# Column halves of the down and output projections on alternating bank sets, and the normed rows transposed by DMA, in an eight-core hybrid encoder layer

**Trace summary.** How to read it: one execution, slowest core, us unless ns; L and a number is a source line. 1 busy time by engine, 2 the same in 40 slices (tenths; PEclk the granted TensorE clock), 3 DMA queues, 4 the chain that set the end, 5 groups by cost and what they waited for, 6 DMA issues and landing times.

```text
span 3896.7 us, 49721 instructions; the slowest of 8 cores (3868.8 to 3896.7 us)
## 1 busy us (share of the span) xinstructions
PE 3335.5 (86%) x17326; PEld 1539.7 (40%) x17326; DVE 1102.4 (28%) x2580; ACT 1015.2 (26%) x1638; POOL 521.3 (13%) x415
## 2 busy tenths in 40 slices
PE   0139976879999998999989998999899998999976
PEld 0124433334444443444444444444344444444433
DVE  0212223432323223322332223322332233232221
ACT  0012112422242125122432224212512243222320
POOL 1111000100021002200210012000220021002200
PEclk9759976789989999999999999999899999999888
DMA  9999999975524443444434442444244443444223
GB/s 152 144 206 192 196 209 197 149 206 194 179 76 130 141 144 121 130 146 140 142 110 139 146 173 87 130 141 151 106 129 145 141 141 115 140 141 158 88 92 103
DMA packets 244098, 562.18 MB, mean 144 GB/s; under 512 B 38944, under 2 KB 115088, under 8 KB 243856
## 3 DMA queue, kind: packets, MB, share of 16 engines
q1 hardware_dynamic: 140192, 472.97, 38.7%
q0 software_dynamic: 103664, 86.03, 15.6%
HBM read 593.61 MB, written 69.13 MB: 170 GB/s over the span
## 4 chain that ended last, share of the span: by engine, by line
PE 74%; issue 6%; DVE 6%; DMA 5%; ACT 4%; another core or an unknown queue 3%; POOL 1%; DVEq 0%; ACTq 0%; SPq 0%; POOLq 0%
PE ps L415 43%; PE ps L456 15%; PE ps L577 3%; PE ps L652 3%; PE ps L479 2%; PE ps L478 2%; DMA wsc<-f1u 2%; DMA ring<-wsc 2%; PE ps L480 2%; ACT tmpB L710 1%; ACT tmpB L693 1%; DMA wsc<-f1d 1%; PE ps L496 1%; PE ps L401 1%
## 5 line engine op out<-in xcount | busy, mean ns | idle before, releaser
L415 PE MATMUL ps<-hT,ring 128*128 128x512 bf16 (+1 forms) x8712 | 1808.6, 370 | 176.6 <-DVE bufABC L950 63.5
L415 PEld LDWEIGHTS ps<-hT,ring 128*128 128x128 bf16 x8712 | 810.6, 102 | 1128.9 <-issue 281.4
L456 PE MATMUL ps<-ring,bufABC 128*128 128x512 bf16 (+1 forms) x2904 | 643.2, 383 | 47.6 <-DMA ring<-wsc 24.2
L725 ACT ACTIVATE sgt<-ps 128x512 f32<-128x512 f32 (+1 forms) x396 | 219.0, 554 | 1112.8 <-PE ps L415 985.3
L950 DVE TENSOR_TENSOR bufABC<-ps,sgt 128x512 bf16<-128x512 f32 (+1 forms) x396 | 250.4, 639 | 836.2 <-PE ps L415 785.9
L456 PEld LDWEIGHTS ps<-ring,bufABC 128*128 128x128 bf16 (+1 forms) x2904 | 285.1, 99 | 404.7 <-issue 73.5
L710 ACT ACTIVATE tmpB<-ps 128x1024 bf16<-128x1024 f32 (+1 forms) x99 | 101.4, 1024 | 1065.7 <-PE ps L456 667.0
L879 DVE TENSOR_TENSOR tmpA<-ps,gb 128x1024 f32<-128x1024 f32 (+1 forms) x51 | 62.3, 1221 | 785.3 <-ACT tmpB L710 785.3
L1111 POOL TENSOR_SCALAR tmpA<-tmpA,rstd 128x1024 f32<-128x1024 f32 x20 | 22.4, 1119 | 1738.4 <-DVE tmpA L879 1738.4
L762 ACT ACTIVATE PT<-ps 128x512 bf16<-128x512 f32 (+2 forms) x268 | 149.4, 573 | 141.7 <-PE ps L480 141.4
L652 PE MATMUL ps<-ring,bufD 128*128 128x512 bf16 (+1 forms) x528 | 130.7, 414 | 31.8 <-DVE hT L864 29.2
(11 more groups left out here) (161 smaller groups left out, 2153.3 us busy)
## 6 DMA issues: line engine op xcount, KB each, us to landing
ring<-wsc SPq DMA_DIRECT2D x891, 512.0 KB, 4.0
xbuf<-xp POOLq DMA_DIRECT2D x8, 2048.0 KB, 8.9
yp<-xbuf POOLq DMA_DIRECT2D x32, 512.0 KB, 6.6
wsc<-win POOLq DMA_DIRECT2D x17, 512.0 KB, 72.1
wsc<-f1g POOLq DMA_DIRECT2D x11, 512.0 KB, 55.3
wsc<-f1u POOLq DMA_DIRECT2D x11, 512.0 KB, 62.6
wsc<-f1d POOLq DMA_DIRECT2D x11, 512.0 KB, 66.6
wsc<-f2g POOLq DMA_DIRECT2D x11, 512.0 KB, 68.8
```

Of the source, the lines that this page charges most:

```text
L415: ins = e.matmul(out=bank(b)[:, 0:NC], lhsT=ring[:, slot, kc * 256 + lc * 128:kc * 256 + (lc + 1) * 128], rhs=rhs[:, kc, 0:NC], start=(kc ...
L456: ins = e.matmul(out=bank(tt * 2 + half)[:P, :], lhsT=act[:, 2 * j + lc, tt * 128:tt * 128 + P], rhs=ring[:, sd, lc * 1024 + half * 512:lc ...
L725: e.activation(out=sgt[:, fc % 2, 0:NC], in_=bank((fc % 2) * 2)[:, 0:NC], func=AF.Silu).then_inc(S["silu"], up("silu", k, fc))
```

**Old kernel.**

| | us |
|---|---|
| timed runs: median, lowest, highest of 3 | 4083.54, 3880.41, 4431.45 |
| the profiled execution, its own time | 3898.32 |
| span of its slowest core | 3896.7 |
| TensorE busy in that span | 3335.5 (86%) |
| TensorE busy from 700 to 3897 us, of 3197 | 2932.8 |
| VectorE, ScalarE, GpSimd busy | 1102.4, 1015.2, 521.3 |

**Computes.**

```python
def swiglu(x, w_gate, w_up, w_down):
    return (jax.nn.silu(x @ w_gate) * (x @ w_up)) @ w_down

def layer_forward(x, mixer, norm_g, f1_g, f1_u, f1_d, w_in, ln_g, ln_b,
                  w_ba, w_bg, w_o, f2_g, f2_u, f2_d):
    x = x + 0.5 * rms_norm(swiglu(rms_norm(x, norm_g[0]), f1_g, f1_u, f1_d), norm_g[1])
    h = rms_norm(x, norm_g[2])
    q, k, v, u, gv, ga, gb = jnp.split(h @ w_in, SPLIT_POINTS, axis=-1)
    u = jax.nn.gelu(u, approximate=False)
    vn = layer_norm(jax.nn.gelu(gv, approximate=False), ln_g, ln_b)
    attn, gm, state = mixer(q, k, v, u, vn)
    merged = jax.nn.sigmoid(ga) * (attn @ w_ba) + jax.nn.sigmoid(gb) * (gm @ w_bg)
    x = x + rms_norm(merged @ w_o, norm_g[3])
    x = x + 0.5 * rms_norm(swiglu(rms_norm(x, norm_g[4]), f2_g, f2_u, f2_d), norm_g[5])
    return x, state
```

**Patch.**

- The logical banks of a phase are mapped to the physical ones with the upper and lower four swapped in every second phase.
- The down projection runs all 22 inner chunks for the left 512 output columns (logical banks 4 to 7), and then for the right 512 (banks 0 to 3). Its weight pieces are cut accordingly: 2 KB of a source row at a time where it was 4 KB. The output projection uses the same banks.
- The post-norm works on halves of 512 columns. The products go to buffers that hold all four row blocks, and the sums of squares of the two halves are added.
- Waits of the down and output projections are per chunk where they were for the last chunk.
- TensorE's transposes of the normed rows are gone: ScalarE issues one DMA transpose per row block (128 rows by 1024 columns of bf16, 256 KB) from hbuf straight into hT, four in a row behind the four scalings. VectorE then multiplies hT by the gain in place.

```diff
@@ -94,6 +94,15 @@
 NPIECE = len(PIECES)
 PER = 33
 BASE = {"F1": 0, "M": PER, "F2": 2 * PER}
+
+
+def down_parts(j):
+
+    if j < 5:
+        return [(0, [4 * j + i for i in range(4)])]
+    if j == 5:
+        return [(0, [20, 21]), (1, [0, 1])]
+    return [(1, [2 + 4 * (j - 6) + i for i in range(4)])]
 
...
-        stmp2 = stmp[:, 0:2, :].rearrange("p a b -> p (a b)")
+        postM = bufABC[:, 8:24, :].rearrange("p a b -> p (a b)").bitcast(F32)
+        postD, postE = scr, ustg
+        pss = sb("pss", [128, 2, 4], F32)
 
         S = {name: es.enter_context(nc.semaphore("s_" + name)) for name in SEMS}
         block = es.enter_context(nc.Block())
 
-        def bank(b):
+        def bank(k, b):
+
+            b = b ^ (4 * (k % 2))
             return ps[:, b * 512:(b + 1) * 512]
 
-        def bankbf(b):
-            return ps[:, b * 512:(b + 1) * 512].bitcast(BF16)
+        def bankbf(k, b):
+            return bank(k, b).bitcast(BF16)
+
+        def bank2(k, b):
+            b = b ^ (4 * (k % 2))
+            return ps[:, b * 512:(b + 2) * 512]
+
+        def post_buf(k, tt):
+
+            if SCHED[k][0] == "M":
+                return postM[:, tt * 1024:(tt + 1) * 1024]
+            return (postD if tt < 2 else postE)[:, (tt % 2) * 1024:(tt % 2 + 1) * 1024]
...
             if kind in ("d1", "d2"):
-                return [(dst.rearrange("p (fc n) -> p fc n", fc=2),
-                         W[kind][j * 256:(j + 1) * 256, :].rearrange("(fc p) n -> p fc n", p=128))]
+                res, at = [], 0
+                for half, fcs in down_parts(j):
+                    r0, n = fcs[0] * 128, len(fcs)
+                    res.append((dst[:, at:at + n * 512].rearrange("p (fc n) -> p fc n", fc=n),
+                                W[kind][r0:r0 + n * 128, half * 512:(half + 1) * 512].rearrange("(fc p) n -> p fc n", p=128)))
+                    at += n * 512
+                return res
...
-            def prenorm(k):
-                tl, hi = SCHED[k][1], k % 2
-                P = tl.P
-                w.wait_ge("identb")
-                for tt in range(tl.ntt):
-                    b = 4 + tt
-                    w.wait_ge("hb", k, tt)
-                    if k:
-                        pk, ptl = SCHED[k - 1]
-                        if serial(k - 1) and b // 2 < ptl.ntt:
-                            w.wait_ge("ym", k - 1, b // 2)
-                        elif ahead(k - 1) and pk == "M":
-                            if b < 6:
-                                w.wait_ge("sgb", k - 1, b + 2)
-                            else:
-                                w.wait_ge("ucopy", k - 1, b)
-                    o = bankbf(b).rearrange("p (c t) -> p c t", c=8)
-                    for kc in range(8):
-                        ins = e.transpose(out=o[:, kc, 0:P], in_=hbuf[:P, tt, kc * 128:(kc + 1) * 128], identity=identb[:P, :P])
-                    ins.then_inc(S["tr"], up("tr", k, tt))
-
             def begin(k, b):
 
-                if k and b // 2 < SCHED[k - 1][1].ntt:
-                    w.wait_ge("ym", k - 1, b // 2)
+                if k and b % 4 < SCHED[k - 1][1].ntt:
+                    w.wait_ge("ym", k - 1, b // 4, b % 4)
...
-                    if j == 10 and ahead(k):
-                        prenorm(k + 1)
...
                     nd, sd = slot_of(k, 22 + j)
                     w.wait_ge("ring%d" % sd, nd)
-                    if j == 0:
-                        w.wait_ge("silu", k, 21)
-                        w.wait_ge("act", k, 21)
-                        if ahead(k):
-                            hT_ready(k + 1)
-                    for tt in range(tl.ntt):
-                        for half in range(2):
-                            for lc in range(2):
-                                ins = e.matmul(out=bank(tt * 2 + half)[:P, :], lhsT=act[:, 2 * j + lc, tt * 128:tt * 128 + P],
-                                               rhs=ring[:, sd, lc * 1024 + half * 512:lc * 1024 + (half + 1) * 512],
-                                               start=(j == 0 and lc == 0), stop=(j == 10 and lc == 1))
-                        if j == 10:
-                            ins.then_inc(S["down"], up("down", k, tt))
+                    at = 0
+                    for half, fcs in down_parts(j):
+                        for tt in range(tl.ntt):
+                            if half == 0 and j == 0:
+                                begin(k, 4 + tt)
+                            elif fcs[0] == 0:
+                                w.wait_ge("act" if tt % 2 else "silu", k, 20 + tt // 2)
+                            for i, fc in enumerate(fcs):
+                                w.wait_ge("act", k, fc)
+                                ins = e.matmul(out=bank(k, 4 - 4 * half + tt)[:P, :], lhsT=act[:, fc, tt * 128:tt * 128 + P],
+                                               rhs=ring[:, sd, at + i * 512:at + (i + 1) * 512],
+                                               start=(fc == 0), stop=(fc == 21))
+                            if fcs[-1] == 21:
+                                ins.then_inc(S["down"], up("down", k, half, tt))
+                        at += len(fcs) * 512
                     if j < 10:
                         ins.then_inc(S["dpiece"], up("dpiece", k, j))
...
-                if ahead(k):
-                    prenorm(k + 1)
-                    hT_ready(k + 1)
-                else:
-                    w.wait_ge("sgb", k, 7)
-                    w.wait_ge("ucopy", k, 7)
-                w.wait_ge("mg", k, 7)
+                    fm_group(k, slot, oc % 2, gmT, bA + 1, NC).then_inc(S["bg"], up("bg", k, oc))
                 for j in range(4):
                     n, slot = slot_of(k, 29 + j)
                     half, j2 = j // 2, j % 2
                     w.wait_ge("ring%d" % slot, n)
                     for tt in range(tl.ntt):
+                        if j == 0:
+                            if tt < 2:
+                                w.wait_ge("sgb", k, 6 + tt)
+                            else:
+                                w.wait_ge("ucopy", k, 4 + tt)
+                        elif j == 2:
+                            w.wait_ge("t2" if tt % 2 else "t1", k, 6 + tt // 2)
                         for kcl in range(4):
                             kc = j2 * 4 + kcl
-                            ins = e.matmul(out=bank(tt * 2 + half)[:P, :], lhsT=mT[:, kc, tt * 128:tt * 128 + P],
+                            w.wait_ge("mg", k, kc)
+                            ins = e.matmul(out=bank(k, 4 - 4 * half + tt)[:P, :], lhsT=mT[:, kc, tt * 128:tt * 128 + P],
                                            rhs=ring[:, slot, kcl * 512:(kcl + 1) * 512], start=(kc == 0), stop=(kc == 7))
-                        if j == 3:
-                            ins.then_inc(S["down"], up("down", k, tt))
-                    if j < 3:
+                        if j2:
+                            ins.then_inc(S["down"], up("down", k, half, tt))
+                    if not j2:
...
+            def hT_read(k):
+
+                if SCHED[k][0] == "M":
+                    w.wait_ge("gb", k, 7)
+                else:
+                    w.wait_ge("up", k, 21)
+
             def prenorm_scale(k):
                 tl = SCHED[k][1]
                 w.wait_ge("nw", ("pre", k), 14)
                 for tt in range(tl.ntt):
                     e.activation(out=hbuf[:tl.P, tt, :], in_=x_of(tl, tt), func=AF.Copy,
                                  scale=rstd[:tl.P, tt:tt + 1]).then_inc(S["hb"], up("hb", k, tt))
-
-            def post_sq(k, newest):
+                for tt in range(tl.ntt):
+                    w.wait_ge("hb", k, tt)
+                    if k > 1:
+                        hT_read(k - 2)
+                    e.dma_start_transpose(out=hTs[k % 2][:, :, tt * 128:tt * 128 + tl.P],
+                                          in_=hbuf[:tl.P, tt, :]).then_inc(S["tr%d" % tt], up("tr%d" % tt, k, by=16))
+
+            def post_sq(k):
+
                 tl = SCHED[k][1]
+                newest = ("post", k - 1) if k else ("pre", 0)
                 w.wait_ge("nw", newest, 0)
-                for tt in range(tl.ntt):
-                    w.wait_ge("down", k, tt)
-                    if tt:
-                        w.wait_ge("sqo", k, tt - 1)
-                    e.activation(out=junk[:tl.P, :], in_=ps[:tl.P, tt * 1024:(tt + 1) * 1024], func=AF.Square,
-                                 accum_out=ssq[:tl.P, tt:tt + 1]).then_inc(S["sqo"], up("sqo", k, tt))
+                for half in range(2):
+                    for tt in range(tl.ntt):
+                        w.wait_ge("down", k, half, tt)
+                        if tt or half:
+                            w.wait_ge("sqo", k, half - (tt == 0), tt - 1 if tt else tl.ntt - 1)
+                        e.activation(out=junk[:tl.P, 0:512], in_=bank(k, 4 - 4 * half + tt)[:tl.P, :], func=AF.Square,
```

(76 more changed lines are left out.)

55 lines of the change are left out of this document (26 added, 29 removed).

**After the run.** Change in run time: -1.7%.

The changed kernel takes 3814.27 us (median; 3811.53 to 3818.80). Its ratio to the kernel before is 0.9825, with a 95% interval of 0.9802 to 0.9849: 1.75% faster. The ratio compares runs in the fast state on both sides; two of the four timed runs of the kernel before were in a slower one (4083.54 and 4431.45 us), which is why its plain median lies so much higher. The profiled execution took 3818.80 us, with a span of 3817.0 us on its slowest core.

A forecast was written before the change was run, and what follows sets the result against it. TensorE was taken as the bound, busy for 2932.8 of 3197 us from 700 us on. From 3898 us, 118 us saved and 110 us added by ScalarE's issues gave 3890 us, between 3765 and 4080.

The forecast's parts named there:

- likeliest class: Whole kernel: a time within 2% of the kernel before, given 0.36, against 0.30 for faster and 0.34 for slower.
- The transposes leave TensorE: Transposes of the normed rows: moving them to DMA takes 54.9 us of work off TensorE.
- the wait for hT: Output projection: TensorE's wait for hT, 26.7 us, disappears.
- ScalarE is held 2.0 us for each issue: Each of 24 full phases: four transpose issues, less 3.4 us of room, cost 4.6 us, 110 us in all.
- The prediction's way to slower: Full phases: each transpose holds ScalarE 4.0 us, costing 12.6 us a phase, 302 us in all; about 4080 us.
- The 110.5 us for hbuf stay: Start and last, serial phase: TensorE's 110.5 us of waits for hbuf remain, the last phase waiting for a DMA instead.
- Of the 57.0 us for act 15 go: Gate and up: of 57.0 us waiting for act, 15 us go because the post-norm ends earlier.
- 20.9 us of the down projection: Down projection: TensorE's wait for the last act, 20.9 us, disappears.

**Why the prediction was right on the time and wrong on where it came from.**

The prediction was 3890 us within 3765 to 4080, most likely within 2% of the kernel before. The kernel took 3814.27 us, ratio 0.9825 (0.9802 to 0.9849), so range and likeliest class hold. The sum behind them does not.

In what follows the start is the time up to the end of the seventh of the 27 phases, by which the weights have been converted, and the stretch behind it runs to the end of the last mixer phase and holds 19 full phases. Times and waits of the two are medians of the eight cores.

**The main cause.** The gain is the down and output projections in column halves, with the post-norm in halves and the finer waits. With all of that and the transposes left on TensorE the kernel took 3763.99 us, ratio 0.9669. The DMA transposes then take back 50 us (3814.27 - 3763.99), 43.2 us of it by the end of the start. Put alone into the kernel before, they made it slower: 3952.9 us, ratio 1.0137.

**"The transposes leave TensorE: 54.9 us, and the wait for hT: 26.7 us."** The first is true of TensorE and bought almost nothing. Behind the start the kernel with DMA transposes took 2595.9 us and that with TensorE's 2602.1 us: TensorE was busy for 36.5 us less and waited 34.6 us more for ScalarE. The second was put down to the wrong part: with the transposes still on TensorE, 5.0 us of the 26.7 were left (from 700 us on, on the slowest cores). The grain of the waits and the banks that the transposes use had both changed, and no run splits these.

**"ScalarE is held 2.0 us for each issue, 4.6 us of stall a phase, 110 us in all."** The mechanism was right and the size was not. Behind the start TensorE's waits for silu and sigmoids grew by 36.0 us (28.3 to 64.3), where 4.6 us in each of 19 phases make 87 us. An issue takes 1.31 us there in the median, and the first two of four run for the most part while ScalarE still computes the scalings, so a SwiGLU phase stands about 1.5 us. With the four issues apart the waits for the silu are gone there (18.7 us before that), those for the sigmoids fell from 46.9 to 32.2 us, and the stretch from 2595.9 to 2555.0 us.

**The step that was missing: the start.** The prediction took one price for the whole span. While the weights are converted the DMA engines are full, and an issue then takes 4.0 us in the median and up to 15.7 us. This is the first full SwiGLU phase of the changed kernel:

```profile
342.79 0.60 ACT L746 ACTIVATE sgt<-ps 128x512 f32<-128x512 f32 x1 [3.07 <-PE ps L422]
...
346.89 23.88 ACTq L718 DMA_TRANSPOSE hT<-hbuf  x3
371.21 1.09 ACT L746 ACTIVATE sgt<-ps 128x512 f32<-128x512 f32 x2 [23.68 <-issue]
```

```profile
371.95 16.76 PE L422 MATMUL ps<-hT,ring 128*128 128x512 bf16 x64 [20.68 <-ACT sgt L746]
```

Three issues hold ScalarE for 23.9 us, no silu is made, and TensorE stands for 20.7 us. It stands like this at three more places of the start:

```profile
252.57 3.57 PE L422 MATMUL ps<-hT,ring 128*128 128x64 bf16 x64 [26.02 <-ACT sgt L746]
...
640.97 1.01 PE L422 MATMUL ps<-hT,ring 128*128 128x64 bf16 x16 [20.78 <-ACT bufABC L812]
...
906.10 3.57 PE L422 MATMUL ps<-hT,ring 128*128 128x64 bf16 x64 [14.50 <-ACT sgt L746]
```

In these four stretches the busy share of the DMA engines, as the profile counts it, is 1.15 to 1.17; from 2100 to 3600 us it is 0.47. In the start TensorE's waits for silu and sigmoids grew from 8.4 us in the kernel before to 85.0 us. At its end the kernel with DMA transposes is 43.2 us behind the one with TensorE's (1026.0 against 982.8 us). With TensorE transposes in only the first five phases 31.7 us of them came back, and of the four long waits one is left, of 13.1 us. The prediction's way to slower, 4.0 us of ScalarE for each issue, is the price that held at the start. The Trainium skill, page "DMA: Bandwidth & Descriptors", section "Issuing engines are not separate DMA queues", says that DMAs issued by different engines run on the same 16 DMA engines and interleave. The trace fits that: the issues on ScalarE's own queue grew from 1.31 to 4.0 us while other queues filled the engines.

That the price came out at all is luck: 76.6 us more of these waits in the start and 36.0 us behind it make 112.6 us, near the 110 us of the sum, but the sum had spread them evenly. Nor did the waits in the start cost their full length, since TensorE also waited less for weights there.

**"The 110.5 us for hbuf stay."** They grew somewhat: TensorE's first wait from 85.9 to 97.6 us and that of the last, serial phase from 24.6 to 31.0 us, on the slowest cores.

**"Of the 57.0 us for act 15 go, and 20.9 us of the down projection."** Both directions were right. The first gave 22.9 us (57.0 to 34.1, from 700 us on, on the slowest cores), and it also gave clock: after 3.15 us of standing 192 matmuls of the kernel before took 43.29 us, and as many of the changed kernel 41.60 us after 1.37 us:

```profile
2437.86 41.60 PE L422 MATMUL ps<-hT,ring 128*128 128x512 bf16 x192 [1.37 <-DVE bufABC L966]
```

That is 1.7 us in such a phase, which the prediction did not count. Behind the start the kernel with the transposes left on TensorE is 90.3 us shorter than the kernel before. Its waits are 59.6 us less (155.9 to 96.4), and for the same matmuls TensorE is busy 31.1 us less (2534.3 to 2503.2), at a granted clock of 0.984 where it was 0.973. So about a third of that gain goes with the higher clock. The second direction is confirmed by putting one wait for the last silu and product back ahead of the down projection, which cost 21.2 us behind the start (2617.1 against 2595.9). A SwiGLU phase fell from 123.13 to 118.27 us with the transposes left on TensorE, and a mixer phase, the last one left out, from 174.98 to 170.89 us.

**What stays open.** The kernel with the transposes left on TensorE is also 29.2 us earlier than the kernel before at the end of the seventh phase (982.8 against 1012.0). Its waits for products are 11.2 us less there (26.4 to 15.1), and no run splits the rest. No run takes the column halves and the post-norm in halves apart either. Without the swap of the bank sets the changed kernel took 3830.67 us, ratio 0.9859 (0.9835 to 0.9882), whose interval overlaps that with the swap, so the swap's share is small or none.

**What to carry to other kernels.**

Split an accumulation by output columns when what follows it is long: the first half's post-processing runs under the second half's matmuls, and only half of it is left at the end. Before a compute engine is given DMA issues, look at its slack and at how full the DMA engines are at that time, since four issues in a row cost ScalarE some 5 us here on half-empty engines and over 20 us on full ones. Work taken from the busiest engine is worth what the engine that takes it over can spare: behind the start 36.5 us less on TensorE came back as 34.6 us more of waiting for ScalarE.

**What the runs showed of the hardware.**

- A stall had a second price in clock: behind 3.15 us of standing TensorE was granted 0.66 of its clock over 5 us, behind 1.37 us the full clock.
- A DMA transpose of 256 KB took 5.6 us in the median from issue to landing from 700 us on, and a plain load of 512 KB from DRAM in the same stretch 3.9 us. The Trainium skill, page "Advanced Engine Details and Errata", section "X-Bar Transpose (TRN2)", calls transposing DMAs as fast as regular ones; by time to landing the trace does not agree. Nor does it by the time of the DMA engines: the transposes' queue moved 25.57 MB in 103008 packets, 248 bytes each, for 4.7% of the 16 engines' span, the queue of the plain loads 472.97 MB for 39.5%, so the transposes took 2.2 times as much for each MB.
- ScalarE's queue issues a DMA while an activation ahead of it still computes (an issue began at 2197.03 us inside a pair of scalings that ran from 2195.77 for 2.18 us), but the silu that stands behind the four issues in the program did not start until they were done (2204.56 us, the last issue ended at 2204.40).
